# Casts of w_up and w_down spread over the mixer and the attention heads, and another route for w_v

## The edit

Of the 44 casts, 20 stay in the `ssd` stage of the first sequence, at every other place of the 48 that the order has for them, and 24 are issued in its attention stage, four in each of heads 1 to 6, at steps 6, 16, 26 and 36. The second half of w_v is cast to its DRAM copy `scr_wv[1]` by a transfer ahead of pair 2, and in both sequences SyncE loads `wv` from the copy once the first half is through. Each store of V is issued when SyncE's list comes to the next unit of V. GpSimd's issue of the second half of w_v ahead of pair 4, with its waits, is gone.

```diff
--- before.py
+++ after.py
@@ -322,6 +322,8 @@
                 yield ("wq", h + 2)
             if b == 0 and h < 4 and k % 10 == 3:
                 yield ("ws", h * 4 + k // 10)
+            if b == 0 and 1 <= h <= 6 and k % 10 == 6:
+                yield ("cu", SSD_CASTS + h * 4 - 4 + k // 10)
             if b == 0 and 1 <= h <= 4 and k in (12, 32):
                 yield ("am", 2 * h - 2 + k // 20)
             if h == 7:
@@ -335,6 +337,7 @@
 
 
 V_START = 8
+SSD_CASTS = 20
 V_PAIR = [2, 2, 2, 2, 3, 3, 4, 6]
 V_ALL = [(n % 16, n // 16) for n in range(32)]
 
@@ -457,19 +460,20 @@
 
 def pool_ssd_order():
 
-    cast = 0
+    cast = word = 0
     for w in POOL_START.split():
         yield first_unit(w)
     for p in range(8):
-        if p == 4:
+        if p == 2:
             yield ("wv", 1)
         if p == 7:
             yield ("qkv", 0)
         for u in pair_units(POOL_PAIR, p):
             if u[0] == "cast":
-                if cast < 44:
+                word += 1
+                if word % 2 and cast < SSD_CASTS:
                     yield ("cast", cast)
-                cast += 1
+                    cast += 1
             else:
                 yield u
     yield from [("ga", 15, 1), ("rs", 15), ("yt", 15)]
@@ -808,7 +812,7 @@
                 i.then_inc(*u.filled)
             elif kind == "v":
                 half = s[2]
-                e.wait_ge(*(d_hv if b else d_wv)[0].at(b, half))
+                e.wait_ge(*(d_hv if b or half else d_wv)[0].at(b, half))
                 u = PS.take("M" if half * 16 + c < V_START else "X", "v", b, c, half)
                 e.wait_ge(*u.empty)
                 for k in range(8):
@@ -1644,6 +1648,12 @@
         e.dma(wq[0][:], wqk_d[0]).then_inc(*d_wq[0].tick(b, 0))
         e.dma(wq[1][:], wqk_d[1]).then_inc(*d_wq[1].tick(b, 1))
 
+    def pool_cast(e, c):
+        if c % 2 == 0:
+            e.dma(scr_u[c // 2], wup_d[c // 2]).then_inc(*d_cu[0].tick(c // 2))
+        else:
+            e.dma(scr_d[c // 2], wdn_d[c // 2]).then_inc(*d_cd[0].tick(c // 2))
+
     def pool_ssd(e, b, minus):
         tail_over(e, b, ())
         def wx_issue(n):
@@ -1660,10 +1670,7 @@
                 pool_first_qkv(e, b)
             elif kind == "wv":
                 if c and b == 0:
-                    e.wait_ge(*PS.of("v", b, 15, 0).full)
-                    e.wait_ge(*d_sv[0].at(0))
-                if c and b == 0:
-                    e.dma(wv[:], wv_d[:, :, c * 512:(c + 1) * 512]).then_inc(*d_wv[0].tick(b, c))
+                    e.dma(scr_wv[1], wv_d[:, :, 512:1024]).then_inc(*d_wv[0].tick(b, 1))
                 if c == 0:
                     for i in range(3):
                         k = e.memset(vst[i][:], 1.0)
@@ -1672,10 +1679,7 @@
                 pass
             elif kind == "cast":
                 if b == 0:
-                    if c % 2 == 0:
-                        e.dma(scr_u[c // 2], wup_d[c // 2]).then_inc(*d_cu[0].tick(c // 2))
-                    else:
-                        e.dma(scr_d[c // 2], wdn_d[c // 2]).then_inc(*d_cd[0].tick(c // 2))
+                    pool_cast(e, c)
             elif kind == "sel":
                 if c == 1:
                     e.wait_ge(*dt_v.at("Rm", b, 0))
@@ -1779,6 +1783,8 @@
                 pool_ra(e, b, s[1])
             elif kind == "am":
                 late_issue(e, s[1] + 2)
+            elif kind == "cu":
+                pool_cast(e, s[1])
             elif kind == "ws":
                 k = s[1]
                 e.wait_ge(*d_wof[0].at(k))
@@ -1891,6 +1897,12 @@
         if b:
             conv_weight(2)
             e.dma(wv[:], scr_wv[0]).then_inc(*d_hv[0].tick(b, 0))
+        def store_v(c, half):
+            n = V_ALL.index((c, half))
+            e.wait_ge(*PS.of("v", b, c, half).out)
+            e.dma(scr_v[c, :, half], vst[n % 3][:]).then_inc(*d_vst[n % 3].tick(b, n))
+
+        last_v = None
         for s in sp_ssd_order():
             kind, c = s[0], s[1]
             if kind == "rows":
@@ -1918,17 +1930,20 @@
                 e.wait_ge(*PS.of("dec", b, c, 3).full)
                 rows(c + 2)
             elif kind == "v":
-                n = V_ALL.index((c, s[2]))
-                if b == 0 and c == 0:
-                    e.wait_ge(*d_wv[0].at(b, s[2]))
-                    e.dma(scr_wv[s[2]], wv[:]).then_inc(*d_sv[0].tick(s[2]))
-                e.wait_ge(*PS.of("v", b, c, s[2]).out)
-                e.dma(scr_v[c, :, s[2]], vst[n % 3][:]).then_inc(*d_vst[n % 3].tick(b, n))
-                if b and n == 15:
+                if b == 0 and c == 0 and s[2] == 0:
+                    e.wait_ge(*d_wv[0].at(b, 0))
+                    e.dma(scr_wv[0], wv[:]).then_inc(*d_sv[0].tick(0))
+                if last_v:
+                    store_v(*last_v)
+                last_v = (c, s[2])
+                if c == 15 and s[2] == 0:
+                    e.wait_ge(*PS.of("v", b, 15, 0).full)
+                    e.wait_ge(*d_sv[0].at(0))
+                    e.wait_ge(*d_wv[0].at(0, 1))
                     e.dma(wv[:], scr_wv[1]).then_inc(*d_hv[0].tick(b, 1))
+        store_v(*last_v)
         if b == 0:
             e.wait_ge(*d_sz[0].at())
-            e.wait_ge(*d_sv[0].at(1))
 
     def sp_attn(e, b):
         ssd_over(e, b)
```

## The program it belongs to

```python
def reference(x, c, ...):                 # x (16, 2048, 1024) float32
    for l in range(DEPTH):                # DEPTH is 1
        mod = jax.nn.silu(c) @ w_ada[l] + b_ada[l]
        shift1, scale1, gate1, shift2, scale2, gate2 = ...
        h = rms_norm(x, norm1_g[l]) * (1 + scale1) + shift1
        x = x + gate1 * hybrid_token_mixer(h, ...)
        h = rms_norm(x, norm2_g[l]) * (1 + scale2) + shift2
        x = x + gate2 * conv_ffn(h, w_up[l], conv_ffn_w[l], conv_ffn_b[l], w_down[l])

def hybrid_token_mixer(h, w_in, ...):
    q, k, v, z, xbc, dt = jnp.split(h @ w_in, ...)     # 1024 each for q, k, v, z; xbc 1536; dt 16
    # q, k normalised per head (8 heads of 128); attention over the own block of 256 keys
    # and the top 3 past blocks, ranked by q . mean_block(k)
    y_attn = rms_norm(moba_attention(q, k, v), attn_norm_g)
    # xbc: causal convolution of width 4, SiLU; SSD scan in chunks (16 heads of 64, state 128);
    # plus the skip term, times silu(z), then a norm per group
    y_ssm = rms_norm(ssd_chunked(...) ... * silu(z), ssm_norm_g)
    return jnp.concatenate([y_attn, y_ssm], axis=-1) @ w_out

def conv_ffn(h, w_up, conv_w, conv_b, w_down):
    u = causal_dwconv(h @ w_up, conv_w, conv_b)        # width 3, 2 x 2816 channels
    g, val = jnp.split(u, 2, axis=-1)
    return (jax.nn.silu(g) * val) @ w_down
```

## Baseline

| what | value |
| --- | --- |
| median of 3 runs | 2623.1 us (2621.21 to 2653.93) |
| the profiled execution | 2617.77 us, span 2616.2 us on core 4 |
| spans of the 8 cores | 2591.9 to 2616.2 us |
| PE, DVE, ACT, POOL busy | 92%, 60%, 57%, 39% |
| chain that ended last | PE 70%, DMA 8%, DVE 6%, issue 6%, ACT 6%, POOL 3% |
| DMA packets | 303.37 MB, mean 116 GB/s |
| `scr_wup<-w_up` | 22 issues, 512 KB each, 8.8 us to landing |
| `scr_wdown<-w_down` | 22 issues, 256 KB each, 6.9 us to landing |
| `wv<-w_v` | 2 issues, 1024 KB each, 15.6 us to landing |
| `wv<-scr_wv` | 2 issues, 1024 KB each, 5.8 us to landing |

### Profiler output for the unedited kernel

The page is one execution under the profiler, slowest core; times in us unless marked ns, Lnnn a source line. Parts: engine busy times, 40 slices in busy tenths (PEclk is TensorE's granted clock), DMA queues, the critical chain, the costliest instruction groups (busy, mean ns, idle before and its releaser), DMA issues.

```text
span 2616.2 us, 50411 instructions; the slowest of 8 cores (2591.9 to 2616.2 us)
## 1 busy us (share of the span) xinstructions
PE 2400.7 (92%) x14440; PEld 1237.9 (47%) x14440; DVE 1579.8 (60%) x3128; ACT 1490.9 (57%) x2966; POOL 1009.0 (39%) x1366
## 2 busy tenths in 40 slices
PE   2779888888989999999998999999997999999998
PEld 2534344444555544444454444445554554444444
DVE  1669774555663375648475899657775337474654
ACT  3557665766883263427263777579887336252432
POOL 4445555222114533335354355611112553343333
PEclk9889999999989999999999999999998999999999
DMA  9665657676223164526333222142223216343441
GB/s 221 129 146 119 130 104 155 164 155 147 78 77 131 49 201 129 169 89 216 91 106 124 72 60 77 36 138 66 67 74 115 73 61 223 96 153 97 122 129 49
DMA packets 115848, 303.37 MB, mean 116 GB/s; under 512 B 13584, under 2 KB 32336, under 8 KB 113728
## 3 DMA queue, kind: packets, MB, share of 16 engines
q1 hardware_dynamic: 98864, 253.95, 30.4%
q0 software_dynamic: 16720, 46.21, 11.7%
HBM read 308.23 MB, written 54.87 MB: 139 GB/s over the span
## 4 chain that ended last, share of the span: by engine, by line
PE 70%; DMA 8%; DVE 6%; issue 6%; ACT 6%; POOL 3%; SPq 1%; DVEq 0%; ACTq 0%; POOLq 0%
PE ps L114 62%; PE ps L117 4%; PE ps L121 4%; DMA wof<-w_out 2%; DVE accv L139 2%; DMA xt<-x 2%; DMA wx<-scr_wx 2%; ACT agv L124 1%; DVE agv L139 1%; POOL actT L127 1%; ACT junk L124 1%; DMA mk<-scr_mask 1%; ACT PT L124 1%; ACT L124 1%; SPq L162 1%
## 5 line engine op out<-in xcount | busy, mean ns | idle before, releaser
L114 PE MATMUL ps<-hT,wup 128*128 128x512 bf16 x2816 | 616.3, 379 | 0.0
L139 DVE SCALAR_TENSOR_TENSOR agv<-ps,pfm_sb,agv 128x511 f32<-128x511 f32 x704 | 481.7, 742 | 53.6 <-ACT agv L124 38.8
L114 PEld LDWEIGHTS ps<-hT,wup 128*128 128x128 bf16 x2816 | 275.5, 98 | 327.8
L124 ACT ACTIVATE agv<-ps,pfm_sb 128x512 f32<-128x512 f32 x352 | 266.0, 777 | 259.5 <-POOL actT L127 165.5
L127 POOL TENSOR_TENSOR actT<-agv 128x512 bf16<-128x512 f32 x176 | 224.1, 1273 | 370.2 <-ACT agv L124 338.5
L124 ACT ACTIVATE PT<-ps 128x512 bf16<-128x512 f32 (+3 forms) x640 | 316.1, 538 | 73.8 <-PE ps L114 69.1
L114 PE MATMUL ps<-wdn,actT 128*128 128x512 bf16 x1408 | 309.3, 379 | 1.4 <-POOL actT L127 1.4
L127 DVE TENSOR_TENSOR tb<-ps,gate_bc 128x512 f32<-128x512 f32 x128 | 88.5, 691 | 341.4 <-PE ps L114 341.4
L127 POOL TENSOR_TENSOR x<-x,tb 128x512 f32<-128x512 f32 x128 | 162.6, 1270 | 333.4 <-DVE tb L127 310.3
L117 PE MATMUL ps<-vtok,PT 128*128 128x129 bf16 x2176 | 231.1, 224 | 38.6 <-DVE PT L127 33.1
L114 PE MATMUL ps<-hT,wqk 128*128 128x512 bf16 x1024 | 257.0, 384 | 7.4 <-DVE kT L139 5.0
(11 more groups left out here) (181 smaller groups left out, 3610.4 us busy)
## 6 DMA issues: line engine op xcount, KB each, us to landing
wup<-scr_wup SPq DMA_DIRECT2D x176, 512.0 KB, 3.8
mk<-scr_mask SPq DMA_DIRECT2D x96, 256.0 KB, 3.7
x<-x SPq DMA_DIRECT2D x48, 512.0 KB, 4.1
wx<-scr_wx SPq DMA_DIRECT2D x82, 256.0 KB, 2.8
y<-x SPq DMA_DIRECT2D x32, 512.0 KB, 5.1
scr_wup<-w_up POOLq DMA_DIRECT2D x22, 512.0 KB, 8.8
wdn<-scr_wdown SPq DMA_DIRECT2D x22, 512.0 KB, 5.2
scr_v<-vst SPq DMA_DIRECT2D x64, 132.0 KB, 1.9
```

The source lines that it names most:

```text
L114: return NO_INST if self.h is None else self.h.matmul(out, lhsT=lhsT, rhs=rhs, start=start, stop=stop)
L124: return NO_INST if self.h is None else self.h.activation(out=out, in_=in_, func=func, **kw)
L139: return NO_INST if self.h is None else self.h.scalar_tensor_tensor(out=out, in0=in0, scalar=scalar, in1=in1, op0=op0, op1=op1)
```

## Timing with the edit

Change in run time: +0.68%.

The changed kernel is 0.68% slower: the ratio of its time to that of the kernel before is 1.0068, with a 95% interval of 1.0039 to 1.0097 (three runs of 2641.75 to 2645.04 us; three of the kernel before, of 2621.21 to 2653.93 us). At 2623 us that is about 18 us. The profiled execution took 2641.75 us. Runs in which the cores of a die show a lower granted clock and take longer are left out of every ratio; here these were one of each kernel, of 2869.33 us and, before, of 2875.51 us.

What follows compares the result with a forecast made beforehand. The prediction took PE to bound the kernel, stopping for transfers where the change acts. Some 24 us gained in the first mixer less some 15 us lost in attention made it 9 us faster: 2614 us, range 2596 to 2633 us.

Steps and rivals of the forecast that it cites:

- the cost of the casts in the heads: First sequence's attention: heads 1 to 3 lose 4 to 5 us each, heads 4 to 6 about 1 us each, some 15 us.
- the strongest way against itself: Attention heads: SyncE's twelve w_out slices each land 3 us later, heads lose 36 us, kernel about 2635 us; no chance given.
- The gain in the first mixer: First sequence's mixer: 8.8 us w_v wait and about 3 us clock, about 8 us convolution-weight waits and 4 us clock; some 24.
- its 18.4 us of waits for convolution weights: First sequence's mixer: PE waited 18.4 us in four waits; about 8 us less expected with fewer than half the casts.
- One row: Attention heads 1 to 6 before the change: PE waits 29.5 us, nearly all for masked probabilities whose mask rows arrive late.

## Afterwards

### Why the prediction was wrong

The forecast was 9 us faster, 2614 us in a range that ended at 2633 us; the kernel became 0.68% slower (ratio 1.0068, interval 1.0039 to 1.0097), about 18 us.

The main cause is the 24 casts in the attention heads. The first sequence's attention went from 331.0 to 375.4 us, 44 us longer; with all 44 casts put back into the mixer stage, the rest of the change kept, it took 335.4 us, so the casts account for 40 of the 44.

- The step that failed is the cost of the casts in the heads. It was taken as 4 to 5 us in each of heads 1 to 3 and 1 us in each of heads 4 to 6, some 15 us in all. By the time from one head's mask store to the next it measured 10.3, 8.8 and 6.0 us for heads 1 to 3 and 6.5, 6.7 and 1.5 us for heads 4 to 6, 39.8 us together. The mechanism had been named (the cast at step 6 meets the mask, the others the slices of w_out); the sizes were worked out from no row. What had not been counted is that the mask goes through DRAM: two stores of 5 and 7 KB, a wait until they have landed, and only then the loads. From the issue of the stores to the first load it took 5.3, 4.8, 4.6, 4.8, 3.6 and 1.9 us in heads 1 to 6 before, and 8.3, 9.9, 9.2, 7.3, 7.8 and 4.8 us after. With the four casts of a head at steps 16 to 31 instead of 6 to 36 these trips were 4.0 to 5.7 us in heads 1 to 5 again, heads 4 to 6 lost 4.3 us where they had lost 14.7, and the kernel's ratio to before was 1.0005. With only the six casts of step 6 in the heads, the other 38 in the mixer, the stage still took 353.8 us, and heads 1 to 3 lost 15.4 us of the 25.1 that they lose with all 24.
- The forecast had named as the strongest way against itself that each of twelve slices of w_out lands 3 us later, at 36 us and a kernel of 2635 us. That came true in part. The slices issued in heads 1 to 3 landed 2.1, 3.2 and 2.8 us later in the mean, and these heads lost 25.1 us. (Twelve slices are the work of heads 1 to 3 and not of heads 1 and 2 alone, which have eight.) With the casts at steps 16 to 31 the slices were as late, two of them 26.79 and 21.90 us in the chain of one core, and heads 1 and 2 still lost 11.5 and 5.3 us. With eight casts in each of heads 4 to 6 and none in heads 1 to 3, the first three were within 0.7 us of before, and heads 4 to 6 lost 8.6, 11.1 and 3.6 us instead.
- The gain in the first mixer was forecast at 24 us; it was 20.8 us (342.1 to 321.3 us), and three further kernels with thinned casts took 319.2 to 324.6 us. PE's waits for w_v and for convolution weights went to nothing in the changed kernel. But the forecast gave part of the gain to the new route of w_v, and its 18.4 us of waits for convolution weights were those of one core: the mean of 8 cores was 6.9 us, with 11.1 us for w_v. With all the casts left in that stage the new route took the w_v wait away, and the mean wait for convolution weights rose to 28.0 us (on one core 15.6 of 24.3 us for the loads right behind the copy of w_v, which now runs among the casts); the stage took 358.6 us. So the thinned casts are what the gain needs. What the route adds to it no run shows, for none has thinned casts with the old route.
- Storing V one unit later was counted as nothing. It cost 7.4 us in the second sequence's mixer, 324.8 to 332.2 us, where no cast runs: with three V buffers, ScalarE stopped 6.5 us for a buffer whose store SyncE issued only after the rows of the cumulative decays, and PE stood 4.2 to 5.4 us behind it. With the store put back alone that stage took 325.3 us, while the first sequence's mixer took 3.3 us more (324.6 us).
- One row was read too strongly as well: PE's waits in the attention heads before the change were given as 29.5 us, nearly all of them for masked probabilities. The 29.5 us are that wait alone; all of PE's waits in that window add up to 42.3 us.

Measured against the kernel with the same route of w_v and all casts in the mixer, moving and thinning them gained 37.3 us in the first mixer (358.6 to 321.3 us) and lost 40.0 us in the attention: by these traces a transfer of the cost and not a saving. The timed ratios of these two kernels to before, 1.0028 (0.9993 to 1.0064) and 1.0068 (1.0039 to 1.0097), overlap.

The sum by stages is 20.8 us gained, 44.4 and 7.4 us lost. That is 30 us in the profiled executions, against 18 us timed; the execution traced for the kernel before was shorter than the runs it was compared with, and no trace tells in which stage. It is not settled either how the 44 us split between the collision with the mask and the load in heads 1 to 3: taking the casts off steps 6 and 36 gave back 15 us, and having only those of step 6 cost 18 to 23. In heads 4 to 6 the casts of step 6 alone cost 4.7 us and four casts at later steps alone 4.3, but the changed kernel 14.7; whether both delays together pass what these heads can absorb, or the cast of step 36 does it, no run separates. And 6.1 of the 44 us lie ahead of the first mask store, where the first slice of w_out took 30.6 us to land in place of 24.5; that cause is open.

### What to carry to other kernels

Before moving background transfers into a stage that looks less loaded, list the round trips through DRAM that the stage waits on, and place the transfers behind them: in heads 4 to 6 here, four casts a head after the mask's trip cost 4 us over three heads, and four at steps 6 to 36, the first of them 1 us ahead of it, cost 15. Judge the room head by head and not by the stage's mean: the DMA share before was 0.54 over the stage, but 0.84, 0.72 and 0.70 in heads 1 to 3 and 0.40, 0.22 and 0.30 in heads 4 to 6 (means of 8 cores), and in heads 1 and 2 the casts cost 12 and 5 us even off step 6. A store moved one unit later in a queue takes one buffer of slack away, and the stretch to check is where that queue stops for something else.

### What the runs showed of the hardware

- A small store on one engine's queue is held up by a large transfer on another's. Two mask stores of SyncE, 12 KB together, took 9.17 us to land when GpSimd had issued a 512 KB cast 1.0 us before them, and 2.8 to 5.9 us in chains of the same core without a cast just ahead; with the casts of step 6 moved away, the means of 8 cores from the stores' issue to the first load fell from 8.3, 9.9 and 9.2 us in heads 1 to 3 to 5.3, 4.0 and 4.7. The Trainium skill, "DMA: Bandwidth & Descriptors", section "Issuing engines are not separate DMA queues", says that transfers started by different engines run on the same 16 DMA engines and interleave; this trace agrees.
- The delay falls on whatever transfers come next. With eight casts in a head from step 12 on, a link of mask row loads in the chain of core 5, 4.5 to 8.9 us before, grew to 20.85 to 23.42 us, and the trip of the mask in the next head, 5, to 9.2 us (mean of 8 cores) from 3.6. A 1 MB copy of w_v among the casts was followed by loads of 256 KB that took 13.6 to 27.4 us, on one core, where they took 2.5 to 9.4 before.
- Where PE stopped more, its granted clock was lower. Over the first attention stage the granted clock was 0.93 on core 4 before and 0.89 on core 5 after:

```profile
450.00:779.00 329.00, 282.33 (x2198) 162.56 (x2199) 201.31 (x588) 253.64 (x516) 68.54 (x159) 0.93 0.54 129
```

```profile
419.00:798.00 379.00, 289.42 (x2197) 165.15 (x2197) 201.98 (x588) 255.13 (x516) 80.22 (x183) 0.89 0.65 139
```

The same matmuls are 7 us longer in busy time, 282.33 to 289.42 us, and the other 43 us by which the window is longer are stops. In the mean of 8 cores the clock went from 0.93 to 0.88 and the busy time from 281.6 to 292.2 us.
